# Holding ten split weight pairs at once so that tile 0 runs ahead of tile 1 through the attention output, the first queries and the first top-k

**Profiler page.** How to read it: one execution, slowest core, us unless ns; L and a number is a source line. 1 busy time by engine, 2 the same in 40 slices (tenths; PEclk the granted TensorE clock), 3 DMA queues, 4 the chain that set the end, 5 groups by cost and what they waited for, 6 DMA issues and landing times.

```text
span 1244.4 us, 14945 instructions
## 1 busy us (share of the span) xinstructions
PE 1081.4 (87%) x5092; PEld 743.5 (60%) x5092; DVE 776.5 (62%) x1525; ACT 462.1 (37%) x984; POOL 738.3 (59%) x445
## 2 busy tenths in 40 slices
PE   6999988999877778777777777999999997999997
PEld 5877544554423223232232233999989996998996
DVE  2526987769668577685775555414444453867976
ACT  4754332231221211212112123546666435444442
POOL 6354766656434434344443341886697985888884
PEclk9999999999999998999999999899999998999999
DMA  7436999999999999999999996753444553555552
GB/s 270 173 119 273 382 421 420 420 420 421 421 421 421 421 421 416 398 421 421 421 422 421 419 413 264 258 191 110 146 160 144 187 179 135 179 192 188 186 187 84
DMA packets 65810, 372.27 MB, mean 299 GB/s; under 512 B 7592, under 2 KB 8720, under 8 KB 32656
## 3 DMA queue, kind: packets, MB, share of 16 engines
q0 software_dynamic: 36864, 268.45, 52.2%
q1 hardware_dynamic: 27696, 98.07, 23.9%
q10 hardware_dynamic: 1184, 4.88, 1.1%
HBM read 369.79 MB, written 1.06 MB: 298 GB/s over the span
## 4 chain that ended last, share of the span: by engine, by line
PE 49%; DMA 27%; DVE 13%; ACT 5%; issue 3%; POOL 2%; DVEq 0%; SPq 0%; POOLq 0%; ACTq 0%
DMA arena<-in_peer_uv,idx_all 27%; PE ps L1540 12%; PE ps L1273 11%; PE ps L1275 11%; PE ps L1274 11%; DVE arena L1088 5%; POOL w_hl L348 2%; PE ps L1581 1%; ACT prob L574 1%; DVE yT L1246 1%; ACT prob L488 1%; PE ps L1502 1%; DVE wts L1097 1%; DVE arena L1244 1%; ACT w_hl L415 1%
## 5 line engine op out<-in xcount | busy, mean ns | idle before, releaser
L1540 PE MATMUL ps<-arena,prob 128*128 128x512 f32 x1024 | 484.3, 620 | 123.8 <-ACT prob L574 123.3
L348 POOL TENSOR_TENSOR w_hl<-ring,w_hl 128x1024 fp32r<-128x1024 f32 x176 | 443.5, 2529 | 140.3 <-ACT w_hl L415 138.9
L359 POOL DMA_INDIRECT arena<-in_peer_uv,idx_all x256 | 288.6, 1127 | 350.0 <-PE ps L1540 311.2
L1540 PEld LDWEIGHTS ps<-arena,prob 128*128 128x128 f32 x1024 | 190.4, 195 | 406.2 <-ACT prob L574 208.4
L1088 DVE CUSTOM_DVE_ANT_0 arena<-arena,xn 128x1024 f32<-128x1024 f32 x256 | 324.3, 1269 | 152.3 <-DMA arena<-in_peer_uv,idx_all 149.5
L1273 PE MATMUL ps<-xT,w_hl 128*128 128x256 f32 x848 | 245.0, 289 | 5.7 <-DVE xT L809 3.3
L1274 PE MATMUL ps<-xT,w_hl 128*128 128x256 f32 x848 | 241.9, 285 | 0.0
L1275 PE MATMUL ps<-xT,w_hl 128*128 128x256 f32 x848 | 241.9, 285 | 0.0
L415 ACT ACTIVATE w_hl<-ring 128x1024 fp32r<-128x1024 f32 x176 | 185.4, 1057 | 109.1 <-PE ps L1275 102.5
L569 ACT ACTIVATE gel<-acts 128x2 f32<-128x2 f32 x129 | 26.2, 203 | 404.1 <-DVE acts L1088 404.0
L1273 PEld LDWEIGHTS ps<-xT,w_hl 128*128 128x128 f32 x848 | 164.7, 194 | 8.3 <-issue 5.7
(11 more groups left out here) (222 smaller groups left out, 1011.4 us busy)
## 6 DMA issues: line engine op xcount, KB each, us to landing
ring<-in_weights SPq DMA_DIRECT2D x178, 512.0 KB, 3.5
arena<-in_peer_uv,idx_all POOLq DMA_INDIRECT x256, 13.3
arena<-in_rg_weights ACTq DMA_DIRECT2D x1, 2048.0 KB, 9.2
x<-in_x SPq DMA_DIRECT2D x2, 512.0 KB, 4.7
bias<-rel_scratch SPq DMA_DIRECT2D x1, 1024.0 KB, 7.7
arena<-in_subkeys SPq DMA_DIRECT2D x1, 1024.0 KB, 5.7
out_x<-x ACTq DMA_DIRECT2D x2, 512.0 KB, 2.6
arena<-in_band SPq DMA_DIRECT2D x1, 768.0 KB, 9.3
```

The costliest lines, as they stand in the source:

```text
L348: pool.tensor_tensor(pair[:, 1, :], ring[:, n % RING, :], pair[:, 0, :].bitcast(F32), ALU.subtract).then_inc(w_lo, 1)
L359: pool.indirect_dma_start(uv_slot(n), None, A["peer_uv"], bass.IndirectOffsetOnAxis(idx_all[:, h, c:c + 1], 0))\
L1540: j = pe.matmul(banks(2 + 2 * t + half), diag[:, n % GRING, :], uv_slot(n)[:, D + half * 512:D + (half + 1) * 512], start=False, stop=(h = ...
```

**Timings so far.**

| what | us |
|---|---|
| median of three runs (1246.35 to 1251.92) | 1250.86 |
| the profiled execution | 1246.27 |
| its span | 1244.4 |
| TensorE busy | 1081.4 |
| VectorE busy | 776.5 |
| GpSimd busy | 738.3 |
| ScalarE busy | 462.1 |

**Reference program.**

```python
a = swa_attention(q, k, v, ...)            # 8 heads, window 128, sinks, relative bias
b = pool_mixer(p, pool_w, pool_scale)      # trailing means over 2, 4, 8, 16 tokens, then a product
x = x + jnp.concatenate([a, b], axis=-1) @ w_out
h2 = rms_norm(x, norm2_g)
# peer(h2): 8 heads, for each token the best 16 of 128 * 128 experts
q = (ht @ wq).reshape(T, 8, 2, 128)
sc = jnp.einsum('thpd,hpnd->thpn', q, subkeys)
v1, i1 = lax.top_k(sc[:, :, 0], 16)
v2, i2 = lax.top_k(sc[:, :, 1], 16)
cand = (v1[..., :, None] + v2[..., None, :]).reshape(T, 8, 256)
best, pos = lax.top_k(cand, 16)
experts = i1[pos // 16] * 128 + i2[pos % 16]
gates = softmax(best)
act = gelu(einsum('tkd,td->tk', u_tab[experts], ht))
x = x + einsum('tk,tkd->td', gates * act, v_tab[experts])
x = second_block(x, ...)                   # attention, recurrent branch, MLP: dense products
```

**Patch.**

- Ten split pairs are held at once: homes for them are cut from `pq_hl`, a new `late_hl` and `extra_hl`, and tile 1's half of `xT` (`split_pair`, `PRIOR`, `OWN_HOME`). The eight blocks of the output weights and the two of the first queries so stay until both tiles have used them.
- TensorE, ScalarE and VectorE take tile 0 alone through softmax, pooled means, output products, residual, norm, first queries, first scores and first top-k. Tile 1's part of each follows behind.
- The residual, the sum of squares and the normalised row are done in halves of 512 columns.
- The first two query blocks are laid out anew on the host and multiplied in row form: tokens on the output's partitions, 256 columns at a time. Two transposes bring the result to the form that the key scores read.
- The first eight experts of tile 0 come from the best 8 by 8 candidates (`first_eight`); the second rounds of the top-k follow in `next_eight`, behind tile 1's `pooled_lo` and `heads_lo`.
- `keep_busy` is dropped. The waits ahead of gathers 0, 1, 4 and 6 are others. The slots of the gather ring are taken in another order.

```diff
 W_Q, W_KV, W_P, W_OUT, W_PQ = 0, 4, 6, 10, 18
 W_X2, W_QK2, W_G2, W_V2, W_GATES = 34, 42, 58, 66, 74
 SPLIT_LATE = W_PQ + QUERIES_FIRST + 2
+PRIOR = {13: 5, 14: 6, 15: 7, 16: 4, 17: 9, 18: 8, 19: 9, 20: 12, 21: 13, 22: 14, 23: 15, 24: 16}
+OWN_HOME = (8, 9, 10, 11, 12)
 W_BA, W_BL, W_OUT2, W_MLP, W_END = 90, 98, 106, 114, 178
 
-F_P, F_PQ, F_X2, F_QK2, F_RG, F_G2, F_GATES = 0, 4, 20, 28, 44, 60, 68
-F_BA, F_BL, F_UP = 84, 92, 100
+F_P, F_PQ, F_X2, F_QK2, F_RG, F_G2, F_GATES = 0, 2, 18, 26, 42, 58, 66
+F_BA, F_BL, F_UP = 82, 90, 98
 
 C_N1, C_PS, C_AP, C_CW, C_CB, C_BA, C_BI, C_LAM, C_MP, C_QG, C_END = 0, 8, 12, 20, 52, 60, 68, 76, 84, 92, 94
...
+
+def xn_at(k, t, half=1):
+
+    if k == 1:
+        return 2 + 2 * t + half + 1
+    return t + 1 if k == 0 else 2 * k + t + 3
+
+
+def p_at(b, t, hh=0):
+
+    return 4 + t if b else 1 if t == 0 else 2 + hh
 
...
         def split_pair(n):
 
-            return pq_hl[:, n - W_PQ] if W_PQ <= n < W_PQ + QUERIES_FIRST else w_hl[:, n % SPLIT]
+            if n in (W_P + 2, W_P + 3):
+                return pq_hl[:, n - W_P - 2]
+            if n in (W_PQ, W_PQ + 1):
+                return pq_hl[:, n - W_PQ]
+            if n in (W_OUT, W_OUT + 1):
+                return late_hl[:, n - W_OUT]
+            if n in (W_OUT + 2, W_PQ + 2):
+                return extra_hl
+            if n == W_OUT + 7:
+                return xT[:, :, :, P:SEQ]
+            return w_hl[:, n % SPLIT]
...
             for n in range(W_PQ + QUERIES_FIRST):
                 split_lo(n)
@@ -363,17 +419,20 @@
             for h in range(PH):
                 for c in range(SLOTS):
                     if h == 0 and c == 0:
-                        pool.wait_ge(half_decoded, TOPK_STAGES - 10)
+                        pool.wait_ge(band_mm, 2)
+                        pool.wait_ge(half_decoded, 9)
                     elif h == 0 and c == TOPK // 2:
                         pool.wait_ge(tk, topk_at(0, 0) + TOPK_STAGES)
                     elif c == 0 or (h == 0 and c == TOPK):
                         pool.wait_ge(tk, topk_at(h, c // TOPK) + TOPK_STAGES)
+                    if h == 0 and c == 1:
+                        pool.wait_ge(pv_done, 4)
                     if h == 0 and c == 4:
-                        pool.wait_ge(w_used, W_OUT + 8)
+                        pool.wait_ge(w_used, W_OUT + 2)
                     if h == 0 and c == 6:
                         for n in range(W_PQ + QUERIES_FIRST, SPLIT_LATE):
                             split_lo(n)
-                        pool.wait_ge(w_used, W_PQ + QUERIES_FIRST)
+                        pool.wait_ge(w_used, W_OUT + 8)
...
             def square_root(r, t):
-                act.wait_ge(sq_done, norm_at(r, t) + 1 if r else 2)
-                act.activation(root[:, t:t + 1], ssq[:, t:t + 1], ACT.Sqrt, bias=eps_col[:],
-                               scale=1.0 / D).then_inc(root_done, 1)
+                act.wait_ge(sq_done, norm_at(r, t) + 1)
+                if r == 1:
+                    act.wait_ge(half_sq, 2 * t + 2)
+                act.activation(root[:, t:t + 1], ssq[:, t:t + 1], ACT.Sqrt,
+                               bias=half_eps[:, t:t + 1] if r == 1 else eps_col[:], scale=1.0 / D).then_inc(root_done, 1)
...
-                if n >= SPLIT and not W_PQ <= n < W_PQ + QUERIES_FIRST:
-
-                    act.wait_ge(w_used, at(n - SPLIT + 1, step))
-                act.activation(split_pair(n)[:, 0, :], ring[:, n % RING, :], ACT.Identity).then_inc(w_hi, 1)
+                if n >= SPLIT and n not in OWN_HOME:
+
+                    act.wait_ge(w_used, at(PRIOR.get(n, n - SPLIT) + 1, step))
+                act.activation(split_pair(n)[:, 0], raw(n), ACT.Identity).then_inc(w_hi, 1)
...
@@ -450,31 +510,30 @@
                 for half in range(2):
                     i = act.copy(v1[:, t, :, half, :], banks(6 + t)[:, P:2 * P].rearrange("p (k d) -> p k d", d=HD))
                 i.then_inc(v1_done, 1)
+            split_hi(W_OUT)
             act.wait_ge(qkms, 1)
             act.activation(qk_root[:], qk_ss[:], ACT.Sqrt, bias=eps_col[:], scale=1.0 / HD).then_inc(qkroot, 1)
+            act.wait_ge(spx, 2)
+            act.activation(sp[:, 1, :], sp[:, 0, :], ACT.Exp).then_inc(spa, 1)
 
...
-            pool_features(0)
-            split_hi(W_P + AHEAD)
-            pool_features(1)
             act.wait_ge(qkT_done, 1)
             act.activation(qT[:, 0].rearrange("p a b -> p (a b)"), banks(2), ACT.Identity,
                            scale=cols[:, C_QG:C_QG + 1]).then_inc(qkT_evac, 1)
             act.wait_ge(qkT_done, 2)
             act.activation(kT[:], banks(3)[:, 0:SEQ], ACT.Identity,
                            scale=cols[:, C_QG + 1:C_QG + 2]).then_inc(qkT_evac, 1)
+            pool_features(0)
+            split_hi(W_OUT + 1)
+            pool_features(1)
             act.wait_ge(qkT_done, 3)
             act.activation(qT[:, 1].rearrange("p a b -> p (a b)"), banks(4), ACT.Identity,
                            scale=cols[:, C_QG:C_QG + 1]).then_inc(qkT_evac, 1)
-            split_hi(W_P + AHEAD + 1)
-            pool_features(2)
-            split_hi(W_P + AHEAD + 2)
-            act.wait_ge(spx, 2)
-            act.activation(sp[:, 1, :], sp[:, 0, :], ACT.Exp).then_inc(spa, 1)
-            split_hi(W_P + AHEAD + 3)
+            split_hi(W_OUT + 2)
+            split_hi(W_OUT + 3)
...
-                    i = act.activation(prob_view(t)[:, h, :], prob_view(t)[:, h, :], ACT.Exp,
+                    to = banks(5, 2)[:, h * P:(h + 1) * P] if b == 0 and t == 0 else prob_view(t)[:, h, :]
+                    i = act.activation(to, prob_view(t)[:, h, :], ACT.Exp,
...
-            exponentials(0, 0, lambda: pool_features(3))
-            for t in range(NT):
+            def pool_rows_out(t):
+
                 act.wait_ge(pool_mm, t + 1)
-                act.copy(q_pool[:, t].rearrange("p a b -> p (a b)"), banks(t)).then_inc(q_pool_done, 1)
-            for g in range(4):
-                act.wait_ge(band_mm, g // 2 * 2 + 2)
-                act.activation(yT[:, 0, 4 + g, :], banks(2 + g // 2)[:, g % 2 * SEQ:(g % 2 + 1) * SEQ], ACT.Identity,
-                               scale=cols[:, C_PS + g:C_PS + g + 1]).then_inc(pool_evac, 1)
-            exponentials(0, 1)
-            split_hi(W_OUT + 3)
+                act.copy(q_pool[:, t].rearrange("p a b -> p (a b)"), banks(7 if t else 1)).then_inc(q_pool_done, 1)
+
+            def pooled_out(t):
+
+                act.wait_ge(band_mm, t + 1)
+                for g in range(4):
+                    act.activation(yT[:, 0, 4 + g, t * P:(t + 1) * P], banks(1 if t else 6)[:, g * P:(g + 1) * P], ACT.Identity,
+                                   scale=cols[:, C_PS + g:C_PS + g + 1]).then_inc(pool_evac, 1)
+
+            exponentials(0, 0, lambda: pool_features(2))
+            pool_features(3)
+            split_hi(W_OUT + 4)
+            pool_rows_out(0)
+            evac_probT(0, range(0, 1))
+            pooled_out(0)
+            split_hi(W_OUT + 5)
             for kv in range(KV):
                 heads_out(0, kv)
-            split_hi(W_OUT + 4)
-            evac_probT(0, range(2, 4))
-            split_hi(W_OUT + 5)
-            evac_probT(0, range(4, 6))
             for n in range(W_OUT + 6, W_PQ + QUERIES_FIRST):
                 split_hi(n)
+            exponentials(0, 1)
             load_root_table()
 
             def mix_square(t):
-                act.wait_ge(mix_added, t + 1)
-                act.activation(xn[:, t, :], x[:, t, :], ACT.Square, accum_out=ssq[:, t:t + 1]).then_inc(sq_done, 1)
+                act.wait_ge(mix_added, 2 * t + 1)
+                act.activation(xn[:, t, 0:512], x[:, t, 0:512], ACT.Square,
+                               accum_out=half_ssq[:, t:t + 1]).then_inc(half_sq, 1)
+                act.wait_ge(half_sq, 2 * t + 1)
+                act.activation(half_eps[:, t:t + 1], half_ssq[:, t:t + 1], ACT.Identity, bias=eps_col[:],
+                               scale=1.0 / D).then_inc(half_sq, 1)
+                act.wait_ge(mix_added, 2 * t + 2)
+                act.activation(xn[:, t, 512:D], x[:, t, 512:D], ACT.Square,
+                               accum_out=ssq[:, t:t + 1]).then_inc(sq_done, 1)
                 square_root(1, t)
 
             mix_square(0)
-            for kv in range(KV):
-                heads_out(1, kv)
+            pool_rows_out(1)
             evac_xT(1, 0, None)
+            evac_probT(0, range(2, 3))
 
             def query(m):
                 act.wait_ge(w_used, W_PQ + m + 1)
                 act.activation(qpT[:, m // 2 % 2, m % 2, :], banks((F_PQ + m) % 2)[:, 0:SEQ],
                                ACT.Identity).then_inc(proj_evac, 1)
 
-            def query_rows(m, t):
-                act.activation(qpT[:, 0, m, t * P:(t + 1) * P], banks(6 * t + m)[:, t * P:(t + 1) * P],
-                               ACT.Identity).then_inc(proj_evac if t else q0_evac, 1)
+            def first_queries(t):
+
```

(333 more changed lines are left out.)

167 lines of the change are left out of this document (106 added, 61 removed).

**Outcome.** About level: a run takes 0.31% less time than it did.

| | before | after |
|---|---|---|
| median, us | 1247.92 | 1244.57 |
| lowest to highest, us | 1245.00 to 1251.92 | 1241.74 to 1247.63 |
| span of the profiled execution, us | 1244.4 | 1241.7 |

Ratio 0.9969, 95% interval 0.9960 to 0.9979: faster by 0.3%, 3.4 us by the medians, where 14.5 were forecast (from 1250.86, the median at hand then). The time lies in the stated range; the gain is under a quarter of the one forecast. The 18 times of the kernel before fall into two groups, nine from 1245.00 to 1247.06 and nine from 1248.78 to 1251.92, so its median lies in a gap between them and can shift by a microsecond from one series to the next.

A forecast was written before the change was run, and what follows sets the result against it. DMA engines, full from 140 us at 421 GB/s, were the bound. Savings of 12, about 3 and about 3.5 us (18.5) less 4 of starving leave 14.5: 1236 us, range 1228 to 1247.

The forecast's parts named there:

- The time moves with the start of the gather stream: DMA engines full from 140 us until after 750 us, so the start and first slot refills of the gathers set the time.
- about 4 us more than before: Gather ring: stream starves about 4 us more, eight gathers landed by about 103, first slot free at 108 to 112.
- The ninth gather at 108 to 112, because 11.22 us of idle multiplying go: First ring slot, which the ninth gather awaits: estimated at 108 to 112 us against 124.89, with TensorE's idle multiplying gone.
- The first gather at 82: Start of the gather stream: first gather leaves at about 82 us instead of 100.81.
- the queries: Tile 0's queries no longer share TensorE with tile 1's head rows: about 3 us off the first gather.
- the short top-k: Tile 0's top-k ahead of the first gather: about 3.5 us saved, half of 7.3.
- The 12 us for tile 0's way to its residual: Up to tile 0's residual: 12 us saved from tile 1's softmax, pooled half and waits for weights.
- The rival of the prediction, a falling clock: TensorE pauses in the norms, clock falls from 1.00, ninth gather near 139, time about 1265; slower had chance 0.07.
- the feared case: After a pause in the norms, roughly 25 us of tile 1's remaining work take twice as long at the lower clock.

**Why the prediction was wrong.**

**The main cause of the outcome.** The ring of gathers has eight slots, and a ninth gather leaves only when the first slot has been multiplied. The change let the first gather leave 7.76 us earlier (93.05 against 100.81 us), but the ninth only 0.47 us earlier (124.42 against 124.89). In between the DMA engines ran dry, with a share of 0.02 from 118 to 126 us. The ninth did not follow because a chain through tile 1 frees its slot, and the change left that chain about as long as it was. What was won is the ninth gather's 0.47 us, and a lead because all eight first gathers had landed by then: the last of the 256 gathers left 2.03 us earlier in the profiled executions (751.28 against 753.31 us). The medians differ by 3.4 us, 0.3%, where over 0.5% had been given a chance of 0.80; the lead's share of them is a remainder and was not measured by itself. Holding the first gather back by 10.6 us raised the time by only 0.56 us, with the ninth 2.4 us earlier there (at an equal ninth gather it cost 2.9 us by the medians); with the first gather moved by less than 0.8 us, moving the ninth by +3.13 and by -3.13 us moved the time by +3.47 and -3.12 by the medians, by about +3.0 and -2.1 by the ratios to the kernel before.

**"The time moves with the start of the gather stream": the wrong gather.** The DMA engines are full from 140 us on, as was said (421 to 424 GB/s, share 1.01). But the start that counts is the ninth gather. That the eight slots would starve was foreseen, but at about 4 us more than before, a term that no row gives: a slot free at 108 to 112 and eight gathers landed by 103 leave 5 to 9 us, and the kernel before did not starve there at all (share 1.00 from 118 to 126 us). It was about 8 us, as much as the first gather had won. With the ninth gather where it was, nothing of a still earlier first gather could have counted beyond the lead of eight landed gathers.

**"The ninth gather at 108 to 112, because 11.22 us of idle multiplying go": the step that failed.** It measured 124.42. The idle products stood in a wait: in the kernel before tile 1's residual was added at 103.69 us, when VectorE had finished tile 0's top-k, and its norm was ready at 107.9, while the idle products ended at 108.7 and the transposes that read the norm began at 110.5: at most 2.5 us of the 11.22 lay on the way. Leaving them out of the kernel before cost 0.2% (1249.97 us, ratio 1.0020, 1.0004 to 1.0037): TensorE stood still for 7.45 us, its clock fell to 0.50, tile 1's first queries began only 1.13 us earlier and took 8.4 us instead of 5.6, and the ninth gather left at 127.94. What leads to the ninth gather is a chain of tile 1: its head products, residual, norm, transposes and first queries, with tile 0's first dots behind them in VectorE's order and the first gelu behind tile 1's queries in ScalarE's. The change put tile 1's head products back (they end at 105.3 us, before at 95.6). That used up the time in which TensorE had waited: its first queries began at 113.80 us instead of 112.78. In row form they took 3.1 us instead of 5.6, of which 1.49 were left at the first gelu behind the added transposes, and the ninth gather got out 0.47 us from where it had been.

**"The first gather at 82": it left at 93.05.** Of the three terms the queries were forecast at 3 us and gave 2.2 (from tile 0's residual to the top-k 11.4 us instead of 13.6), and the short top-k at 3.5 and gave 2.6 (4.7 us instead of 7.3). The 12 us for tile 0's way to its residual gave 2.9. From scores to residual the order did win 8.5 us, 27.7 instead of 36.2, but the scores themselves were put into softmax 5.6 us later, at 49.34 instead of 43.75. That loss was not looked for: ScalarE was told to split two weight blocks ahead of the squares of q and k, waited 7.31 us for the first to land, and TensorE stood still for 6.5 us and went on at a granted clock of 0.50. With the old order of the first 35 us put back the ninth gather left at 121.16 and the kernel took 1241.41 us, 3.2 less.

**A second loss that was not looked for.** Tile 0's second top-k round ends at 107.4 us, and tile 1's residual waits for it. One instruction of it, 0.17 us elsewhere, takes 5.28 us, from 100.29 until GpSimd has finished two splits of weights at 105.5. With those splits put behind the eighth gather the instruction took 0.17 us again, but tile 1's norm, which they now met, took 6.30 us instead of 1.42, the clock fell to 0.50 in the pause, and the kernel took 1248.04 us. With the splits behind that norm as well, both were short, the ninth gather left at 121.29, and the kernel took 1241.45 us. The Trainium skill, "SBUF — State Buffer", section "SBUF: two separate sides", says that VectorE and GpSimd share a pair of ports as an exclusive lock for a whole instruction, taken by a VectorE operation in a two-port mode or with two SBUF inputs (these only against a GpSimd operation that reads SBUF, as the splits do), and that the loser blocks fully. The trace agrees that VectorE stood until the splits were over: 5.28 us beside two splits of 2.39 and 2.40, and 6.30 beside two of 2.35. The norm reads two SBUF inputs; that the 5.28 us instruction, which reads one, ran in a two-port mode is not shown, and its record begins 0.49 us before that of the first split.

**The rival of the prediction, a falling clock,** did come about in the changed kernel, but in other places than feared: 0.50 in 40 to 45 us ahead of the scores and 0.66 in 80 to 85 us in tile 0's first queries. In tile 1's norm the pauses were short (1.60, 0.52 and 1.28 us) and the clock stayed at 1.00. Where that norm was held up by the splits, the feared case came: after 4.39 us without a product tile 1's first queries ran at 0.50 and took 5.5 us instead of 3.1.

**What stays open.** Whether the front and the splits add up was not settled: the old front with the splits behind the eighth gather took 1244.66 us, but there the splits met the norm again and the front won only 2.3 us at the scores, and the old front with the splits behind the norm was not run. Executions of the same front also differ: tile 0's scores began at 46.6 to 47.5 us in four kernels that share it. Moving tile 0's first dots ahead of tile 1's norm was not tried.

**What to carry to other kernels.**

In a ring of slots a stream starts with the first load that needs a slot back: look up what frees that slot before pricing an earlier first load. Idle work that an engine does in a wait is no time to be won, and it may hold the clock up: here, leaving out 11.22 us of it made the kernel 0.2% slower. When work is put ahead on an engine that goes in order, look at what it waits for, and at whose instructions stand behind it.

**What the runs showed of the hardware.**

A VectorE instruction that met a GpSimd operation between two SBUF tiles took until that operation ended, and could stay held through a second one that followed: 5.28 us instead of 0.17. It need not: with the first gather held back, VectorE got one instruction of 0.16 us in between the two splits, with 2.05 us for the one ahead of it and 2.25 for the one behind. Not all are held. In the changed kernel GpSimd split weights from 70.20 to 74.98 us, and these VectorE instructions in that time were short; the first reads PSUM, the second reads one SBUF tile:

```profile
73.59 0.69 DVE L1048 TENSOR_TENSOR x<-x,ps 128x512 f32<-128x512 f32 x1 [4.22 <-PE ps L1411]
...
74.39 0.20 DVE L1000 RECIPROCAL rden<-den 128x8 f32<-128x8 f32 x1
```

With the splits behind tile 1's norm, at 109.01 to 113.73 us, VectorE's gate product on 128x16 elements took 1.84 us instead of 0.17:

```profile
111.92 1.84 DVE L1202 TENSOR_TENSOR gates<-ex,exr 128x16 f32<-128x16 f32 x1
```
